# Hybrid encoder step on one core: opening weight pieces all on SyncE's DMA queue, opening token pieces all on ScalarE's

## The chip, the cores and the metric

The program runs on one core of a Trainium2 chip. The metric is device time in microseconds (us) of one execution, median of several runs. Data starts in HBM, and the outputs are written back to HBM inside the measured time.

## The reference

Two streams of tokens (a prompt of 512 frames and 32 frames of a running stream, together 544 columns) go through two layers. Each layer is

```
a_in, a_gate, u, v, q, k, vv, g = jnp.split(x @ w_in, IN_SPLITS, axis=-1)
glu = a_in * jax.nn.sigmoid(a_gate)
y_a = jax.nn.silu(layer_norm(causal_dwconv(conv_ext, conv_w, conv_b), conv_ln_g, conv_ln_b))
y_b = jax.nn.gelu(u, approximate=False) * mixed.reshape(bsz, t_len, SGU_CH)
y_c = o.reshape(bsz, t_len, SB_WIDTH)
merged = (gates[:, :, 0] * (y_a @ w_branch[0])
          + gates[:, :, 1] * (y_b @ w_branch[1])
          + gates[:, :, 2] * (y_c @ w_branch[2]))
x = layer_norm(DN_ALPHA * x + merged @ w_out, ln1_g, ln1_b)
f_gate, f_val = jnp.split(x @ w_up, 2, axis=-1)
f = jax.nn.gelu(causal_dwconv(ffn_ext, ffn_conv_w, ffn_conv_b), approximate=False) * f_val
x = layer_norm(DN_ALPHA * x + f @ w_down, ln2_g, ln2_b)
```

with a model width of 1024, branches of width 512 and a feed-forward width of 2816, in float32. The first thing that is computed is a part of `x @ w_in` of the first layer: the gate half of the GLU, for the first 272 of the 544 columns of `x`. Only this opening is touched by the change.

## The kernel before

**Layout.** Activations lie with channels on the 128 partitions and tokens along the free axis. `xT` holds `x` as 8 tiles of 128 channels by 544 tokens; the tokens are worked on in two halves of 272 columns (`dcol(0)`, `dcol(1)`). Weights stream through a ring of three slots (`raw`, `wh`, `wl`, each 128 x 2048 floats, 1024 KB), in chunks of 256 output columns by all 8 channel tiles.

**Three products for one.** Each float32 operand is split into a high part (float32r, made by ScalarE with a copy: `wh` from `raw`, `xh` from `xT`) and a low part (made by VectorE as a difference: `wl` = `raw` - `wh`, `xl` = `xT` - `xh`). TensorE then does three matmuls for each tile of the product: `xh` by `wh` (line 1629), `xl` by `wh` (line 1634) and `xh` by `wl` (line 1635). `wl` lies over `raw` in memory.

**The ring.** SyncE issues the loads of the ring (line 329), waiting for a slot to come free; ScalarE waits for a load and makes `wh` (line 495), VectorE makes `wl` (line 962), TensorE waits for `lo_full` and computes. The order on each engine is written out by hand.

**The opening.** So that TensorE can begin early, the first chunk of weights and the first half of the tokens come in four pairs of pieces, p = 0 to 3. A weight piece is 512 columns of `raw[0]` (128 rows of 2048 bytes, 256 KB; it holds the weights of channel tiles 2p and 2p+1). A token piece is two channel tiles of `xT` by 272 tokens (256 rows of 1088 bytes, 272 KB). Both go by hardware DMA queues: one belongs to SyncE (the profile calls it q1), the other to ScalarE (q10). Pair p has one piece on each queue, and they change sides with p:

| queue | p = 0 | p = 1 | p = 2 | p = 3 | then |
|---|---|---|---|---|---|
| SyncE, q1 | weights (line 340) | tokens (line 342) | weights (340) | tokens (342) | second chunk in two halves (346), second half of the tokens (357), third chunk (329) |
| ScalarE, q10 | tokens (614) | weights (617) | tokens (614) | weights (617) | nothing more in the opening |

The halves of the second chunk are 512 KB each (128 rows of 4096 bytes), the second half of the tokens is 1088 KB in rows of 1088 bytes, the third chunk is 1024 KB in rows of 8192 bytes.

After its issues ScalarE runs, in this order, for each p: wait for weight piece p, make `wh` of it (line 622), wait for token piece p, make `xh` of it (line 624); then the two halves of `wh[1]` (line 628), then `xh` of the second half of the tokens (line 632). VectorE follows with `wl` (line 923) and `xl` (line 916) of each pair, `wl[1]` (line 930) and four more `xl`. TensorE first does some matmuls on a constant (line 1795), whose result nobody reads, and then, from line 1811 on, for each pair twelve matmuls (two channel tiles, two banks, three products each), waiting for `wl` and `xl` of that pair:

```
for t in range(KT):
    if t % 2 == 0:
        pe.wait_ge(lo_full[s0], c.take(lo_full[s0]))
        pe.wait_ge(x_ready[0], c.take(x_ready[0], 2))
```

Then it takes the second chunk (waiting for its first half at once, and for its second half twelve matmuls later), for the same 272 columns, and after that both chunks for the other 272 columns.

The semaphores `w_first[p]` and `x_first[p]` belong to a piece, not to a queue, so who waits for what is the same whichever queue carries a piece.

Of the kernel before, what the change touches and what calls it, by code (L numbers as in the profile page):

```python
# [34 lines left out]
CHUNK = 2048  # L35
# [77 lines left out]
def trunk(nc, adds, x_in, win, wbr, wout, wup, wdn, par_in, bc_in, sguw_in, kc_in, vc_in, gh_in, fh_in,  # L113
          y_out, k_out, v_out, glu_out, ffn_out, sgu_out):
    with ExitStack() as ctx:
        sems = {}

        def sem(name):
            sems[name] = ctx.enter_context(nc.semaphore(name))
            return sems[name]  # L120
# [4 lines left out]
        def sb(name, shape, dt=F32, at=None):  # L125
            size = 4
            for s in shape[1:]:
                size *= s
            off = at
            if at is None:  # L130
                off = top[0]
                top[0] += (size + 31) // 32 * 32
            return nc.alloc_sbuf_tensor_at(name, shape, dt, offset=off)

        xT = sb("xT", [P, KT, T])
# [4 lines left out]
        raw = [sb(f"raw{s}", [P, CHUNK]) for s in range(SLOTS)]  # L140
# [71 lines left out]
        x_first = [sem(f"x_first{p}") for p in range(4)]  # L212
        w_first = [sem(f"w_first{p}") for p in range(4)]
# [83 lines left out]
        GLU = (2, 0, 3, 1)  # L297
# [6 lines left out]
        def dcol(h):  # L304
            return slice(h * HALF, (h + 1) * HALF)
# [13 lines left out]
        def _(sp):  # L319
# [11 lines left out]
            def flat(ap):  # L331
                return ap.rearrange("a p n -> (a p) n")
# [3 lines left out]
            first, second = (flat(win[bass.ds(GLU[n], 1)]) for n in range(2))  # L336
            for p in range(4):
                cols = slice(p * CHUNK // 4, (p + 1) * CHUNK // 4)
                if p % 2 == 0:
                    sp.dma_start(raw[0][:, cols], first[:, cols]).then_inc(w_first[p], 16)  # L340
                else:
                    sp.dma_start(xT[:, 2 * p:2 * p + 2, dcol(0)], x_in[:, 2 * p:2 * p + 2, dcol(0)]).then_inc(
                        x_first[p], 16)
            for p in range(2):
                cols = slice(p * CHUNK // 2, (p + 1) * CHUNK // 2)
                sp.dma_start(raw[1][:, cols], second[:, cols]).then_inc(w_second[p], 16)
# [136 lines left out]
        def _(act):  # L483
# [125 lines left out]


            for p in range(4):
                cols = slice(p * CHUNK // 4, (p + 1) * CHUNK // 4)
                if p % 2 == 0:
                    act.dma_start(xT[:, 2 * p:2 * p + 2, dcol(0)], x_in[:, 2 * p:2 * p + 2, dcol(0)]).then_inc(
                        x_first[p], 16)
                else:
                    act.dma_start(raw[0][:, cols], win[bass.ds(GLU[0], 1)].rearrange("a p n -> (a p) n")[:, cols]).then_inc(
                        w_first[p], 16)
            for p in range(4):
                cols = slice(p * CHUNK // 4, (p + 1) * CHUNK // 4)  # L620
                act.wait_ge(w_first[p], 16)
# [3 lines left out]
            for p in range(2):  # L625
                cols = slice(p * CHUNK // 2, (p + 1) * CHUNK // 2)
# [1456 lines left out]
```

## Time and profile before

| | us |
|---|---|
| median of 3 runs | 1818.14 |
| lowest and highest | 1816.58, 1818.19 |
| the profiled execution, own time | 1816.95 |
| its span, from first to last instruction | 1815.2 |
| TensorE busy | 1799.5 (99% of the span) |
| VectorE busy | 1134.9 (63%) |
| ScalarE busy | 771.3 (42%) |
| mean granted clock of TensorE | 0.999 of full speed |

The profile follows one execution. Times in its views count from the first instruction of the span; the execution's own time is 1.75 us more than the span. A busy row of TensorE is the time in which a matmul was in flight, and matmuls overlap. In the views PE is TensorE, PEld its weight load, DVE VectorE, ACT ScalarE, POOL GpSimd, SP SyncE, and a q behind the name is the engine's instruction queue, where DMAs are issued. "L622" is line 622.

### The profile page before, as it was taken

The numbers are of one execution on the slowest core, as the hardware profiler recorded it, in microseconds if no ns is written. First come the engines' busy times: TensorE is split into PE (matmuls) and PEld (weight loads), VectorE is DVE, ScalarE is ACT, GpSimd is POOL, SyncE is SP. The second block draws the span as 40 slices with busy tenths as digits, with TensorE's granted clock in tenths as the row PEclk, the third lists the DMA queues.
The fourth block names the chain that finished last, engine by engine and source line by source line (L and its number), as shares of the span: only waits on it lengthen the run. The fifth ranks groups of instructions, "written<-read, shape, count | busy, mean of one in ns | idle before, by whom it ended". The sixth has DMA issues, their size and how long they took to land.

```text
span 1815.2 us, 32909 instructions
## 1 busy us (share of the span) xinstructions
PE 1799.5 (99%) x14362; PEld 1758.0 (97%) x14362; DVE 1134.9 (63%) x1737; ACT 771.3 (42%) x1220; POOL 89.4 (5%) x159
## 2 busy tenths in 40 slices
PE   9999999999999999999999999999999999999997
PEld 9998899999999999999999889999999999999997
DVE  5788677654764444446667886776557644445565
ACT  4245432353553444434542564233544544434343
POOL 0024000000100000000000330000001000000000
PEclk9999999999999999999999999999999999999999
DMA  4521122222222222255425111222231222223544
GB/s 170 191 95 48 36 95 70 82 94 94 95 80 82 94 94 92 68 175 184 165 92 190 72 52 55 72 84 92 82 128 70 70 94 94 92 74 103 177 167 137
DMA packets 36512, 186.02 MB, mean 102 GB/s; under 512 B 7376, under 2 KB 11728, under 8 KB 18192
## 3 DMA queue, kind: packets, MB, share of 16 engines
q1 hardware_dynamic: 34960, 178.37, 29.0%
q10 hardware_dynamic: 1408, 5.54, 0.8%
q8 instruction: 113, 1.85, 0.4%
q14 instruction: 31, 0.25, 0.0%
HBM read 176.75 MB, written 7.15 MB: 101 GB/s over the span
## 4 chain that ended last, share of the span: by engine, by line
PE 96%; DVE 1%; ACT 1%; DMA 1%; issue 1%; ACTq 0%; DVEq 0%
PE acc L1629 29%; PE acc L1634 29%; PE acc L1635 29%; PE score L1703 1%; PE small L1751 1%; PE turned L1730 1%; DMA raw<-win 1%; PE score L1635 1%; PE score L1634 1%; PE score L1629 1%; PE small L1763 1%; PE turned L1787 0%; PE score L1905 0%; DMA raw<-wdn 0%; ACT wh L495 0%
## 5 line engine op out<-in xcount | busy, mean ns | idle before, releaser
L1629 PE MATMUL acc<-xh,wh 128*128 128x272 f32 x2944 | 857.1, 291 | 2.4 <-DVE xl L916 2.4
L1634 PE MATMUL acc<-xl,wh 128*128 128x272 f32 x2944 | 847.5, 288 | 0.0
L1635 PE MATMUL acc<-xh,wl 128*128 128x272 f32 x2944 | 846.7, 288 | 0.0
L1629 PEld LDWEIGHTS acc<-xh,wh 128*128 128x128 f32 x2944 | 554.4, 188 | 17.1 <-issue 14.3
L1634 PEld LDWEIGHTS acc<-xl,wh 128*128 128x128 f32 x2944 | 554.1, 188 | 0.1
L1635 PEld LDWEIGHTS acc<-xh,wl 128*128 128x128 f32 x2944 | 553.1, 188 | 0.0
L962 DVE TENSOR_TENSOR wl<-raw,wh 128x2048 fp32r<-128x2048 f32 (+2 forms) x154 | 318.5, 2068 | 202.0 <-ACT wh L495 201.3
L495 ACT ACTIVATE wh<-raw 128x2048 fp32r<-128x2048 f32 (+2 forms) x174 | 305.1, 1753 | 180.8 <-DMA raw<-wdn 134.1
L1629 PE MATMUL acc<-fhh,wh 128*128 128x272 f32 x704 | 204.2, 290 | 0.6 <-DVE xT L1439 0.6
L1635 PE MATMUL acc<-fhh,wl 128*128 128x272 f32 x704 | 202.6, 288 | 0.0
L1634 PE MATMUL acc<-fll,wh 128*128 128x272 f32 x704 | 202.4, 288 | 0.0
L1167 DVE SCALAR_TENSOR_TENSOR acc<-glu,par,acc 128x574 f32<-128x574 f32 x240 | 180.9, 813 | 0.1
L1497 DVE SCALAR_TENSOR_TENSOR cbuf<-gex,par,cbuf 128x546 f32<-128x546 f32 x44 | 34.5, 785 | 198.0 <-ACT cbuf L842 198.0
L1629 PEld LDWEIGHTS acc<-fhh,wh 128*128 128x128 f32 x704 | 132.6, 188 | 1.0 <-issue 0.8
L1634 PEld LDWEIGHTS acc<-fll,wh 128*128 128x128 f32 x704 | 132.4, 188 | 0.2
L1635 PEld LDWEIGHTS acc<-fhh,wl 128*128 128x128 f32 x704 | 132.4, 188 | 0.0
L748 ACT ACTIVATE tmp<-acc,par 128x272 f32<-128x272 f32 x96 | 46.7, 488 | 195.5 <-PE acc L1635 195.2
L1629 PE MATMUL acc<-mh,wh 128*128 128x272 f32 x256 | 74.9, 292 | 0.0
L1111 DVE TENSOR_TENSOR_SCAN keep<-keep,zero 128x128 f32<-128x128 f32 (+4 forms) x68 | 58.9, 866 | 25.4 <-POOL beta L461 16.9
L1634 PE MATMUL acc<-ml,wh 128*128 128x272 f32 x256 | 73.8, 288 | 0.0
L1635 PE MATMUL acc<-mh,wl 128*128 128x272 f32 x256 | 73.5, 287 | 0.0
L851 ACT ACTIVATE fhh<-tmp 128x272 fp32r<-128x272 f32 x88 | 35.2, 430 | 81.9 <-DVE tmp L1525 42.2
(256 smaller groups left out, 2253.9 us busy)
## 6 DMA issues: line engine op xcount, KB each, us to landing
raw<-win SPq DMA_DIRECT2D x50, 1024.0 KB, 4.9
raw<-wup SPq DMA_DIRECT2D x44, 1024.0 KB, 4.9
raw<-wdn SPq DMA_DIRECT2D x32, 1024.0 KB, 4.9
raw<-wbr SPq DMA_DIRECT2D x24, 512.0 KB, 3.5
raw<-wdn SPq DMA_DIRECT2D x16, 768.0 KB, 4.2
raw<-wout SPq DMA_DIRECT2D x8, 1024.0 KB, 4.9
v_out<-vfm ACTq DMA_DIRECT2D x2, 1088.0 KB, 9.5
k_out<-k ACTq DMA_DIRECT2D x2, 1088.0 KB, 4.7
```

The lines of the kernel that those rows point to most:

```text
L495: A(wh[s][:, 0:n], raw[s][:, 0:n], ACT.Copy).then_inc(hi_full[s], c.up(hi_full[s]))
L748: A(tmp[:, b, :], ps[b][:, 0:HALF], ACT.Sigmoid, bias=col(par, PAR["b_gate"] + 8 * BRANCHES[n] + 2 * i + b % 2)).then_inc(acc_free[b], c.u ...
L851: A(row(fhh[b // 2], 2 * i + b % 2, 0, HALF), tmp[:, b, :], ACT.Copy).then_inc(f_hi, c.up(f_hi))
L962: v.tensor_tensor(wl[s][:, 0:n], raw[s][:, 0:n], wh[s][:, 0:n].bitcast(F32), ALU.subtract).then_inc(lo_full[s], c.up(lo_full[s]))
L1111: v.tensor_tensor_scan(keep[b][:, T - w:T][:, ::-1], keep[b][:, T - w:T][:, ::-1], zero[:, 0:1].broadcast_to([P, w]), 1.0, ALU.mult, ALU.a ...
L1167: v.scalar_tensor_tensor(out=acc[:, m, :], in0=glu_at(m, j), scalar=w, in1=acc[:, m, :], op0=ALU.mult, op1=ALU.add).then_inc(vec, c.up(vec))
L1497: v.scalar_tensor_tensor(out=cbuf[:, m, :], in0=gex[:, m, 1:GEX - 1], scalar=col(par, PAR["fw"] + FT + t), in1=cbuf[:, m, :], op0=ALU.mult ...
L1629: first = mm(out, a, xs[0], start=start, stop=False)
L1634: mm(out, a, xs[1], start=False, stop=False)
L1635: return mm(out, b, xs[0], start=False, stop=stop)
L1703: mm(bs[b][:, 0:w], q[rows, ht, i * P:w], k[rows, ht, 0:w], start=True, stop=True).then_inc(s_full[b], c.up(s_full[b]))
L1730: last = pe.transpose(bt[:, kb * P:(kb + 1) * P], beta[n % 2][part][:, kb * P:(kb + 1) * P], ident[:, :])
```

## The change

SyncE issues the four weight pieces one after another and no token piece; ScalarE issues the four token pieces and no weight piece. Sizes, semaphores and everything behind the opening are as before.

```diff
@@ SyncE
             for p in range(4):
                 cols = slice(p * CHUNK // 4, (p + 1) * CHUNK // 4)
-                if p % 2 == 0:
-                    sp.dma_start(raw[0][:, cols], first[:, cols]).then_inc(w_first[p], 16)
-                else:
-                    sp.dma_start(xT[:, 2 * p:2 * p + 2, dcol(0)], x_in[:, 2 * p:2 * p + 2, dcol(0)]).then_inc(
-                        x_first[p], 16)
+                sp.dma_start(raw[0][:, cols], first[:, cols]).then_inc(w_first[p], 16)
             for p in range(2):
                 cols = slice(p * CHUNK // 2, (p + 1) * CHUNK // 2)
                 sp.dma_start(raw[1][:, cols], second[:, cols]).then_inc(w_second[p], 16)
@@ ScalarE
             for p in range(4):
-                cols = slice(p * CHUNK // 4, (p + 1) * CHUNK // 4)
-                if p % 2 == 0:
-                    act.dma_start(xT[:, 2 * p:2 * p + 2, dcol(0)], x_in[:, 2 * p:2 * p + 2, dcol(0)]).then_inc(
-                        x_first[p], 16)
-                else:
-                    act.dma_start(raw[0][:, cols], win[bass.ds(GLU[0], 1)].rearrange("a p n -> (a p) n")[:, cols]).then_inc(
-                        w_first[p], 16)
+                act.dma_start(xT[:, 2 * p:2 * p + 2, dcol(0)], x_in[:, 2 * p:2 * p + 2, dcol(0)]).then_inc(
+                    x_first[p], 16)
```

On SyncE's queue the opening was, before (raw_55 and raw_56 are the first and second slot of the ring):

```order
L340 DMA raw_55<-win 128x512
L342 DMA xT<-x_in 128x2x272
L340 DMA raw_55<-win 128x512
L342 DMA xT<-x_in 128x2x272
L346 DMA raw_56<-win 128x1024 x2
L357 DMA xT<-x_in 128x8x272
```

and is now:

```order
L339 DMA raw_55<-win 128x512 x4
L342 DMA raw_56<-win 128x1024 x2
L353 DMA xT<-x_in 128x8x272
```

Weight pieces 1 and 3 have come over, token pieces 1 and 3 have gone; what follows them has kept its place. On ScalarE the opening was, before:

```order
L614 DMA xT<-x_in 128x2x272
L617 DMA raw_55<-win 128x512
L614 DMA xT<-x_in 128x2x272
L617 DMA raw_55<-win 128x512
L622 ACT_TABLE_LOAD
L622 ACTIVATE wh_52<-raw_55 128x512
L624 ACTIVATE xh<-xT 128x2x272
```

and is now:

```order
L608 DMA xT<-x_in 128x2x272 x4
L613 ACT_TABLE_LOAD
L613 ACTIVATE wh_52<-raw_55 128x512
L615 ACTIVATE xh<-xT 128x2x272
```

Four issues stand ahead of the first activation as before, and the activations have kept their order.

## Rows read from the trace of the kernel before

**Rows 1.** The page: span, and busy time of TensorE.

```profile
span 1815.2 us, 32909 instructions
PE 1799.5 (99%) x14362; PEld 1758.0 (97%) x14362; DVE 1134.9 (63%) x1737; ACT 771.3 (42%) x1220; POOL 89.4 (5%) x159
```

**Rows 2.** Timeline of the opening, TensorE: start, duration, instruction, idle before and releaser.

```profile
7.28 0.36 PE L1629 MATMUL acc<-xh,wh 128*128 128x272 f32 x1 [1.06 <-DVE xl L916]
...
10.34 0.36 PE L1629 MATMUL acc<-xh,wh 128*128 128x272 f32 x1 [1.30 <-DVE xl L916]
...
13.05 0.29 PE L1629 MATMUL acc<-xh,wh 128*128 128x272 f32 x1
...
13.43 0.29 PE L1629 MATMUL acc<-xh,wh 128*128 128x272 f32 x1
```

**Rows 3.** Timeline of the opening, ScalarE and VectorE.

```profile
8.18 0.63 ACT L622 ACTIVATE wh<-raw 128x512 fp32r<-128x512 f32 x1 [1.88 <-DMA raw<-win]
8.72 0.64 ACT L624 ACTIVATE xh<-xT 128x544 fp32r<-128x544 f32 x1
...
9.46 0.72 DVE L916 TENSOR_TENSOR xl<-xT,xh 128x544 fp32r<-128x544 f32 x1
...
12.36 0.73 DVE L916 TENSOR_TENSOR xl<-xT,xh 128x544 fp32r<-128x544 f32 x1
...
13.29 2.52 DVE L930 TENSOR_TENSOR wl<-raw,wh 128x1024 fp32r<-128x1024 f32 x2 [0.21 <-ACT wh L628]
...
16.48 2.30 ACT L632 ACTIVATE xh<-xT 128x544 fp32r<-128x544 f32 x4 [1.92 <-DMA xT<-x_in]
```

**Rows 4.** By line, first 20 us: issue ns, first and last start, time to landing.

```profile
L340 SPq DMA_DIRECT2D raw<-win x2: 393/426/460, 0.8 to 1.7; - x2
DMA to landing us min/median/max: 4.1/5.7/7.3
L342 SPq DMA_DIRECT2D xT<-x_in x2: 418/596/773, 1.3 to 2.2; - x2
DMA to landing us min/median/max: 6.5/7.6/8.6
L614 ACTq DMA_DIRECT2D xT<-x_in x2: 456/460/465, 0.8 to 1.8; - x2
DMA to landing us min/median/max: 4.8/6.5/8.1
L617 ACTq DMA_DIRECT2D raw<-win x2: 485/690/894, 1.3 to 2.3; - x2
DMA to landing us min/median/max: 6.9/7.8/8.8
```

**Rows 5.** DMA queues by stretch: 0 to 5 us, 6 to 7, 8 to 9, 13 to 14.

```profile
q1 hardware_dynamic: 242, 0.37, 30.5%
q10 hardware_dynamic: 261, 0.27, 17.7%
...
q1 hardware_dynamic: 119, 0.19, 50.5%
q10 hardware_dynamic: 119, 0.15, 50.0%
...
q1 hardware_dynamic: 130, 0.21, 55.0%
q10 hardware_dynamic: 129, 0.21, 54.1%
...
q1 hardware_dynamic: 341, 0.38, 114.6%
```

**Rows 6.** Stretches: length, TensorE busy (and more engines where shown), granted clock, DMA share, GB/s.

```profile
9.04:10.34 1.30, 0.00 (x1) 1.00 1.04 418
...
1805.00:1808.00 3.00, 0.00 (x0) 0.00 (x0) 3.00 (x4) 0.52 (x1) 3.00 (x4) 1.00 0.00 0
1810.00:1812.00 2.00, 0.00 (x0) 0.00 (x0) 1.67 (x3) 1.98 (x5) 0.00 (x0) 0.50 0.54 186
```

## The prediction

> **What bounds the kernel now.** I read the page first: TensorE is busy for 1799.5 us of a span of 1815.2 us [rows 1], so in the whole program only 15.7 us are not matmul time, and whatever the edit does shows only as more or less idle time of TensorE. The edit touches the first 10 us. There I read TensorE's timeline: it waits 1.06 us for the first pair of pieces and 1.30 us for the second, released both times by `xl` of VectorE [rows 2]. From 10.34 us on the timeline of the opening shows no further wait for a piece. **So 2.4 us is all that a better opening could give back**, 0.13% of the time. A later opening, on the other hand, is paid in full: behind it TensorE works without a break, and a microsecond that it starts late moves the end by one.
>
> What is late in the second pair is read from ScalarE and VectorE [rows 3]: `wh` began at 8.18 when weight piece 1 landed, `xh` at 8.72, `xl` at 9.46 (0.72 us), and the matmul at 10.34. From the start of `xh` to the matmul that is **1.62 us**; I use it for every pair. One pair lasts TensorE 12 matmuls at the spacing of its stream, three in 0.38 us (from 13.05 to 13.43) [rows 2], so 1.51 us: with the second pair at 10.34, the third is due at 11.85 and the fourth at 13.36. In the run before, `xl` of the fourth ended at 13.09 [rows 3] and, 0.16 us later like the second's, could be read at 13.25: this pair had 0.1 us to spare.
>
> Landing times follow from issue and time to landing [rows 4], taking the shorter one with the earlier issue. Weights 0 to 3: 4.9, 8.2, 9.0, 11.1. Tokens 0 to 3: 5.6, 7.8, 9.9, 10.8. The two pieces of a pair arrived within 1 us of each other.
>
> **What the queues share.** This decides the case. While both queues had work they moved the same number of packets, not of bytes: 119 and 119 between 6 and 7 us with 0.19 and 0.15 MB, 130 and 129 between 8 and 9 us [rows 5]. A packet here is one row of a piece. A weight piece has 128 rows of 2048 bytes, a token piece 256 rows of 1088 bytes. Before, each queue carried both kinds, 768 rows each, and they kept step. **Now SyncE's queue needs 512 turns for its four weight pieces and ScalarE's 1024 turns for its four token pieces.** After its 512 turns SyncE's queue does not stop: the second chunk (256 rows of 4096 bytes) and the second half of the tokens (1024 rows) follow and go on taking every other turn. So weights come early and tokens late, and a pair is worth only its later piece.
>
> **The sum.** Speeds: about 0.42 MB per us when large and small rows mix (0.42 between 8 and 9 us), 0.38 when all have 1088 bytes (341 packets between 13 and 14 us) [rows 5].
>
> Start: by 5.0 us q1 had moved 242 packets and q10 261 [rows 5], including the tiny ones that signal completion (16 to a finished piece). That is weight piece 0 and some 98 rows of what follows it on q1, and nearly all (about 250 rows) of token piece 0 on q10. Now the 98 rows are weights of 2048 bytes, 0.09 MB more, so this point comes at 5.2 us.
>
> 1. 286 weight rows left, each with one token row: 286 x 3136 bytes = 0.90 MB, 2.1 us, until 7.35. Token piece 1 is through after 262 of these turns, at 7.15.
> 2. 256 rows of 4096 bytes, each with a token row: 5184 bytes a turn, 12.3 ns. Token piece 2 needs 232 more turns: at 10.2. The phase ends at 10.5.
> 3. The last 232 rows of token piece 3 against rows of the second half, 2176 bytes a turn: 0.50 MB at 0.38, 1.3 us, until 11.85.
>
> These are times for the average of the 16 engines; a piece lands with its slowest one. The same bookkeeping for the order before gives 6.1 for weight piece 1, 7.8 for token piece 2 and 8.8 for piece 3; they landed at 8.2, 9.9 and 10.8 to 11.1, so 2.1 us behind. I add 2.1: **token pieces 1, 2, 3 land at 9.25, 12.3 and 13.95** in place of 7.8, 9.9 and 10.8.
>
> TensorE: by then the matching `wh` is made, so `xh` starts on landing and the pair can start 1.62 us later. Second pair 10.9 (was 10.34). Third: due at 12.4, possible at 13.9. Fourth: due at 15.4, possible at 13.95 + 1.62 = 15.6 (was 13.36). **The opening ends 2.2 us later.**
>
> The first pair costs nothing: its weights land as before, token piece 0 by 0.2 us later, and the second pair is late in any case. Issuing costs nothing: four issues per engine before and after, 0.4 to 0.9 us each on either engine [rows 4]. Next late would be the second chunk: `wh[1]` stands behind token piece 3 on ScalarE. VectorE's `xl` of it would end at 15.4, and the two halves of `wl[1]` last 2.52 us [rows 3]: from 15.65 to 18.2. TensorE wants the first half at 17.1 (ready 16.9) and the second at 18.6: covered, by 0.2 and 0.4 us. If the cover failed it would cost tenths. The second half of the tokens was taken at 16.48 [rows 3], moves no more bytes ahead of it than before, and is wanted after 23 us: covered.
>
> Bounds of the unknown cost, how far the tokens fall behind. From below: not at all, or a slight gain (first rival). From above: q10 served only when q1's opening is empty; all of this had landed before ScalarE took the second half of the tokens at 16.48 [rows 3], so token piece 3 lands by 16.4, the fourth pair starts at 18.0, and the loss is 4.7 us. I take 2.2, from the equal packet counts, the nearest rows there are.
>
> Against the profiled execution's own 1816.95 this gives 1819.2. That execution was 1.2 us under the median of the three runs, 1818.14; against the median it is **1820.3**. A measurement of this kernel can tell some 0.2% (3.6 us) from no change, so the forecast is a small loss that counts as no change.
>
> **Rivals.**
>
> *The order is kept (chance 0.18).* If an engine serves one queue's whole share of a piece before it turns to the other, pieces alternate as issued: w0, x0, w1, x1, and so on. Then token piece 1 lands at 8.2 and weight piece 1 ahead of it; `xh` starts at 8.2 in place of 8.72, and the second pair at 9.8. The third is held by token piece 2 at 9.9: 9.9 + 1.62 = 11.5 against 11.85, and the fourth follows. Gain 0.3 us: 1817.8. For it speaks that the landings before came in just such an order; against it, that row-by-row turns give the same order when the queues carry mixed pieces, and that 0.19 MB against 0.15 MB at equal counts needs no more than turns by row. The counts over a whole us cannot exclude it. Here a rule of the Trainium skill bears on the change, "DMA: Bandwidth & Descriptors", section "Queues, rings and completion order": an engine goes round the queue rows and drains a whole packet, typically 9 to 17 descriptors, before it switches. Taken so, an engine's share of a piece would be about one turn, and the sum would be this rival's; the rows here count equal numbers of rows, which both readings allow.
>
> *ScalarE's queue is nearly starved (chance 0.12, the other side).* Something beyond equal turns, such as large rows of the second chunk holding the engines, keeps tokens back until SyncE's opening is through. Price 4.7 us: 1822.8, slower by 0.26%. It decides from the point where token piece 3 lands after 15.4 us (fourth pair 3.6 us late). Against it: between 0 and 5 us q10 moved even more packets than q1 [rows 5].
>
> *The clock falls in the longer waits.* The longest wait would be about 1.9 us. In the wait of 1.30 us the granted clock stayed 1.00; at the end TensorE idled through 1805 to 1808 us still at 1.00 and had 0.50 only in 1810 to 1812 [rows 6]. I give it 0.03; twelve matmuls at half speed would cost 1.5 us more, so three pairs make it 4.5 us on top: 1824.8.
>
> **How the numbers follow.** Forecast 0.67, with a range of its own of +1.0 to +3.4 us. Range over the cases: 1817.0 to 1822.9, from the first rival less some scatter to the starved queue. Faster by over 0.2% needs more than the whole idle time of the opening: 0.02. Slower by over 0.2%: the starved queue, the clock and the upper edge of the forecast, 0.16. Within: 0.82.
>
> **What would show it.** Right: weight piece 3 landing before 9.5 us and token piece 3 at 13 to 15; waits of `xh` for the DMA of tokens where ScalarE now waits for weights; TensorE's waits in the opening summing to about 4.6 us against 2.4; q10 still active between 11 and 13 us. Wrong: tokens landing at the old times (the first rival), or a wait of TensorE at the second chunk.

## The result, and the profile after

| | before | after |
|---|---|---|
| median of 22 runs each, us | 1818.01 | 1819.99 |
| lowest, highest, us | 1816.26, 1818.78 | 1818.40, 1824.13 |
| ratio of the two | | 1.0014, 95% interval 1.0008 to 1.0021 |
| profiled execution: own time, span, us | 1816.95, 1815.2 | 1820.09, 1818.4 |

The medians are 1.98 us apart, which is 0.11%. The ratio, 0.14%, is not that of the medians; it stands nearer to the means, which are 2.6 us apart. At 2% the verdict is "same". The interval excludes a ratio of one, and its upper end touches the 0.2% that I had named as the limit of what can be told.

The times of one kernel fall into groups. Before they lie around 1816.7 and around 1818.2; after, around 1818.6, 1819.9 and 1821.9. The lowest groups are 1.9 us apart. What makes the groups is taken up at the end of the experiments.

The page of the changed kernel, against [rows 1]:

```profile
span 1818.4 us, 32909 instructions
PE 1801.5 (99%) x14362; PEld 1759.8 (97%) x14362; DVE 1134.4 (62%) x1737; ACT 771.0 (42%) x1220; POOL 89.7 (5%) x159
```

The timeline of TensorE in the opening, against [rows 2]. Every first matmul of a pair now has a wait before it:

```profile
7.43 0.36 PE L1620 MATMUL acc<-xh,wh 128*128 128x272 f32 x1 [1.17 <-DVE xl L907]
...
9.48 0.37 PE L1620 MATMUL acc<-xh,wh 128*128 128x272 f32 x1 [0.30 <-DVE xl L907]
...
11.54 0.36 PE L1620 MATMUL acc<-xh,wh 128*128 128x272 f32 x1 [0.31 <-DVE xl L907]
...
15.05 0.36 PE L1620 MATMUL acc<-xh,wh 128*128 128x272 f32 x1 [1.77 <-DVE xl L907]
```

The second pair starts at 9.48 in place of 10.34: 0.9 us **earlier**. The third starts at 11.54 (before at 11.92). The fourth starts at 15.05; before, it started at 13.43 [rows 2], where the prediction had calculated 13.36. The fifth, the first of the second chunk, starts at 16.64 in place of 14.95, and that is the loss of the opening: **1.69 us**. The waits sum to 3.5 us, against 2.4. The start is later by more than the waits grew, for two reasons that the rows show: a wait is counted only from the end of the last matmul (0.29 us, while matmuls follow each other every 0.126), and the first two matmuls behind a wait are 0.20 us apart.

ScalarE in the same stretch, against [rows 3]:

```profile
7.08 0.63 ACT L613 ACTIVATE wh<-raw 128x512 fp32r<-128x512 f32 x1 [0.63 <-DMA raw<-win]
7.85 0.66 ACT L615 ACTIVATE xh<-xT 128x544 fp32r<-128x544 f32 x1
...
9.91 0.66 ACT L615 ACTIVATE xh<-xT 128x544 fp32r<-128x544 f32 x1 [0.40 <-DMA xT<-x_in]
10.47 0.62 ACT L613 ACTIVATE wh<-raw 128x512 fp32r<-128x512 f32 x1
13.42 0.66 ACT L615 ACTIVATE xh<-xT 128x544 fp32r<-128x544 f32 x1 [2.33 <-DMA xT<-x_in]
```

Weight piece 3 was worked on at 10.47; then ScalarE waited 2.33 us for token piece 3, the last on its own queue. From its `xh` at 13.42 to the matmul at 15.05 are 1.63 us. The landings, from the times by line (issue, first and last start; time to landing), against [rows 4]:

```profile
L339 SPq DMA_DIRECT2D raw<-win x4: 393/420/748, 0.8 to 2.2; - x4
DMA to landing us min/median/max: 4.3/6.5/7.9
L608 ACTq DMA_DIRECT2D xT<-x_in x4: 465/490/777, 0.8 to 2.3; - x4
DMA to landing us min/median/max: 5.0/7.3/11.1
```

The last weights land at 2.2 + 7.9 = 10.1, the last tokens at 2.3 + 11.1 = 13.4. Token pieces 1 and 2, by ScalarE's rows above, are there at 7.85 or just before and at 9.91: **hardly later than before (7.8 and 9.9)**. Only piece 3 is late, by 2.6 us (13.4 against 10.8).

Packets by queue, against [rows 5], in the stretches 5 to 6 us, 8 to 9, 9 to 10 and 10 to 11:

```profile
q10 hardware_dynamic: 191, 0.19, 54.5%
q1 hardware_dynamic: 85, 0.15, 46.3%
...
q1 hardware_dynamic: 102, 0.31, 77.7%
q10 hardware_dynamic: 104, 0.10, 28.0%
...
q1 hardware_dynamic: 89, 0.29, 75.7%
q10 hardware_dynamic: 85, 0.09, 27.3%
...
q1 hardware_dynamic: 84, 0.31, 76.5%
q10 hardware_dynamic: 86, 0.09, 25.8%
```

From 8 us on the counts are equal and the bytes three to one: the second chunk's rows of 4096 bytes against token rows of 1088. That is the mechanism of the forecast. It holds in far shorter stretches too. In the ten stretches of 0.2 us from 8.6 to 10.6 us the two counts never differ by more than 2; from 9.0 to 9.2 us they are

```profile
q1 hardware_dynamic: 18, 0.06, 76.1%
q10 hardware_dynamic: 17, 0.02, 26.7%
```

With 16 DMA engines, that is about one row of each queue per engine. Between 5 and 6 us the mechanism does not hold: ScalarE's queue took more than twice as many rows as SyncE's. The kernel before had shown this already, in a stretch that stands between two of [rows 5], 5 to 6 us, with tokens on SyncE's queue and weights on ScalarE's:

```profile
q1 hardware_dynamic: 171, 0.19, 55.9%
q10 hardware_dynamic: 108, 0.19, 50.3%
```

One more difference stands far behind the opening. These are TensorE's stretches 219 to 223 us, before and then after (length, busy, granted clock, DMA share, GB/s):

```profile
219.00:223.00 4.00, 4.00 (x34) 1.00 0.00 0
```

```profile
219.00:223.00 4.00, 4.00 (x22) 0.57 0.00 0
```

For some 3.4 us the granted clock was at its lower level (1.2 instead of 2.4 GHz), with TensorE busy throughout; 12 fewer matmuls fit into these 4 us, at 0.126 us each 1.5 us lost. The spans differ by 3.2 us: 1.7 from the opening and 1.5 from here. Matmul by matmul (14362 in each profile) the change is 1.66 us behind from 50 us to 200, 3.07 from 250 to 860, and 3.16 at the end. Whether the second part belongs to the change is looked at in two of the runs below.

### The profile page after: what moved, and what is told of

Same layout as the page of the kernel before. It is cut to its first block, busy times and chain, and to the rows that moved or that the text cites. A ratio compares the mean times of both kernels' runs of the same rounds, so it can differ in the third digit from the quotient of the medians.

```text
span 1818.4 us, 32909 instructions
## 1 busy us (share of the span) xinstructions
PE 1801.5 (99%) x14362; PEld 1759.8 (97%) x14362; DVE 1134.4 (62%) x1737; ACT 771.0 (42%) x1220; POOL 89.7 (5%) x159
## 4 chain that ended last, share of the span: by engine, by line
PE 96%; DVE 1%; DMA 1%; ACT 1%; issue 1%; ACTq 0%; DVEq 0%
PE acc L1620 29%; PE acc L1625 29%; PE acc L1626 29%; PE score L1694 1%; PE small L1742 1%; PE turned L1721 1%; DMA xT<-x_in 1%; PE score L1626 1%; PE score L1625 1%; PE score L1620 1%; PE small L1754 1%; PE turned L1778 1%; PE score L1896 0%; DMA raw<-wdn 0%; ACT wh L491 0%
```

## The experiments

**Theory A**: the queues take turns row by row, and token piece 3 is late because the rows of the second chunk, behind the short list of weight rows on SyncE's queue, take every other turn. **Rival B**: four pieces of short rows in one queue are slow in themselves. All edits are shown against the changed kernel. The times are medians; the ratio is not theirs, but compares all the runs, and its 95% interval follows in brackets.

### The mirrored version

```diff
@@ SyncE
-                sp.dma_start(raw[0][:, cols], first[:, cols]).then_inc(w_first[p], 16)
+                sp.dma_start(xT[:, 2 * p:2 * p + 2, dcol(0)], x_in[:, 2 * p:2 * p + 2, dcol(0)]).then_inc(
+                    x_first[p], 16)
@@ ScalarE
-                act.dma_start(xT[:, 2 * p:2 * p + 2, dcol(0)], x_in[:, 2 * p:2 * p + 2, dcol(0)]).then_inc(
-                    x_first[p], 16)
+                cols = slice(p * CHUNK // 4, (p + 1) * CHUNK // 4)
+                act.dma_start(raw[0][:, cols], win[bass.ds(GLU[0], 1)].rearrange("a p n -> (a p) n")[:, cols]).then_inc(
+                    w_first[p], 16)
```

> The queues trade places: the four token pieces go by SyncE's queue, with the second chunk behind them, and the four weight pieces by ScalarE's. Theory A (queues take turns row by row; in the change the large rows of the second chunk, which stand behind the short list of weight rows, take every other turn from token piece 3): ScalarE's queue is empty after 512 turns and SyncE's then runs alone, so nothing overtakes the tokens. Token piece 3 lands at 10.5 to 11.3 us (13.4 in the change), the fourth pair of TensorE starts at 12.5 to 13.1 (15.05 in the change, 13.36 before), time 0.3 to 0.8 us under the kernel before. Rival B (four token pieces of short rows in one queue are slow in themselves, whatever is beside them): token piece 3 lands at 13 us or later and the time is as with the change, +2 us.

Median of 10 runs 1817.26 against 1818.21 before, ratio 0.9996 (0.9986 to 1.0005). The landings of its tokens by line:

```profile
L339 SPq DMA_DIRECT2D xT<-x_in x4: 435/458/696, 0.8 to 2.3; - x4
DMA to landing us min/median/max: 4.9/6.7/7.8
```

Token piece 3 lands at 10.1, earlier than expected, and the timeline marks one wait in the opening. The first pair and the fourth:

```profile
7.69 0.36 PE L1622 MATMUL acc<-xh,wh 128*128 128x272 f32 x1 [0.55 <-DVE xl L909]
...
12.49 0.29 PE L1622 MATMUL acc<-xh,wh 128*128 128x272 f32 x1
```

The fourth pair starts 0.94 us ahead of the kernel before (13.43). All tokens are on one queue with the same short rows, and the last is 3.3 us earlier than in the change: rival B falls.

### The second chunk by ScalarE's queue

```diff
@@ SyncE
-            for p in range(2):
-                cols = slice(p * CHUNK // 2, (p + 1) * CHUNK // 2)
-                sp.dma_start(raw[1][:, cols], second[:, cols]).then_inc(w_second[p], 16)
@@ ScalarE, behind the token pieces
+            for p in range(2):
+                cols = slice(p * CHUNK // 2, (p + 1) * CHUNK // 2)
+                act.dma_start(raw[1][:, cols], win[bass.ds(GLU[1], 1)].rearrange("a p n -> (a p) n")[:, cols]).then_inc(
+                    w_second[p], 16)
```

> The change, but the two halves of the second chunk are issued by ScalarE behind its token pieces. Behind the weights SyncE's queue now has the second half of the tokens (rows of 1088 bytes). Theory A: a turn costs token piece 3 about 5.7 ns instead of 12.3, so it lands at 10.5 to 11.5 and the fourth pair starts near 12.8; but the second chunk, behind it, lands later, at 13.5 to 15.5 (11.7 to 13.5 in the change), and TensorE's next wait may stand there: time between 1 us under and 1 us over the kernel before. Rival B: token piece 3 stays at 13 us or later, fourth pair at 15.

1819.08 (10 runs) against 1818.21, ratio 1.0006 (0.9996 to 1.0015). ScalarE and TensorE:

```profile
11.93 0.66 ACT L616 ACTIVATE xh<-xT 128x544 fp32r<-128x544 f32 x1 [0.32 <-DMA xT<-x_in]
...
13.64 1.06 ACT L620 ACTIVATE wh<-raw 128x1024 fp32r<-128x1024 f32 x1 [1.05 <-DMA raw<-win]
```

```profile
12.07 0.36 PE L1621 MATMUL acc<-xh,wh 128*128 128x272 f32 x1 [0.32 <-DVE xl L908]
16.10 0.36 PE L1621 MATMUL acc<-xh,wh 128*128 128x272 f32 x1 [0.79 <-DVE wl L922]
```

Token piece 3 lands at 11.9, 1.5 us earlier than in the change but 0.4 later than expected; the fourth pair follows the third without a wait at 13.65, and TensorE waits next for the first half of the second chunk (0.79 us), of which ScalarE makes `wh` from 13.64 on. The wait has moved, as theory A said. The edit has a price that the expectation left out: ScalarE issues two more transfers ahead of its first activation (until 4.65 us, in the change 3.15), and the first pair starts at 8.10 in place of 7.43.

### Weight rows of 1024 bytes

```diff
-                sp.dma_start(raw[0][:, cols], first[:, cols]).then_inc(w_first[p], 16)
+                for half in range(2):
+                    at = slice(p * 512 + half * 256, p * 512 + half * 256 + 256)
+                    sp.dma_start(raw[0][:, at], first[:, at]).then_inc(w_first[p], 16)
@@
-                act.wait_ge(w_first[p], 16)
+                act.wait_ge(w_first[p], 32)
```

> The change, but each weight piece goes as two transfers of 256 columns, so its rows have 1024 bytes and the four pieces have 1024 rows, as many as the tokens; SyncE issues four transfers more. Theory A: equal numbers of rows keep the queues in step as before: weight pieces land later than in the change (piece 3 at 10.5 to 11.5 instead of about 10), token piece 3 lands at 10.8 to 11.8 and the fourth pair starts at 12.6 to 13.6; time within 1 us of the kernel before. Rival B: token piece 3 at 13 us or later; time +2 us or more.

1817.70 (10 runs) against 1818.21, ratio 0.9999 (0.9990 to 1.0008). Token piece 3 landed at 2.3 + 7.3 = 9.6, earlier than either theory said. Now the weights are late, and the first and second pair with them:

```profile
8.03 0.36 PE L1622 MATMUL acc<-xh,wh 128*128 128x272 f32 x1 [1.33 <-DVE xl L909]
10.49 0.36 PE L1622 MATMUL acc<-xh,wh 128*128 128x272 f32 x1 [0.70 <-DVE xl L909]
```

The fourth pair followed without a wait at 13.58, 0.15 us later than before and inside the range of theory A. The counts by queue from 5 to 6 and from 8 to 9 us:

```profile
q10 hardware_dynamic: 243, 0.25, 71.9%
q1 hardware_dynamic: 96, 0.09, 27.1%
...
q1 hardware_dynamic: 314, 0.29, 84.1%
q10 hardware_dynamic: 97, 0.09, 25.4%
```

With rows of almost equal length the queues did *not* keep step from 5 to 7 us: the tokens, 256 rows to a transfer, again took more than two rows for one of weights, 128 to a transfer. That speaks against the bytes of a row as what slows the weights in this phase, and equal turns by row do not describe it. (SyncE's eight issues last until past 5 us; this run does not separate that from the length of the rows.) From 8 to 9 us ScalarE's queue moved the last 97 of its 1088 packets, so unequal counts say nothing there. The tokens were through before the first row of the second chunk moved, so no long row passed them: with theory A, that is why they landed so early, but no run here tests it apart.

### Token piece 3 by SyncE, ahead of the second chunk

```diff
@@ SyncE, behind the weight pieces
+            sp.dma_start(xT[:, 6:8, dcol(0)], x_in[:, 6:8, dcol(0)]).then_inc(x_first[3], 16)
@@ ScalarE
-            for p in range(4):
+            for p in range(3):
                 act.dma_start(xT[:, 2 * p:2 * p + 2, dcol(0)], x_in[:, 2 * p:2 * p + 2, dcol(0)]).then_inc(
```

> The change, but token piece 3 is issued by SyncE, behind the weights and ahead of the second chunk: 768 rows on each queue ahead of it, as before. Theory A: token pieces 1 and 2 land as in the change (7.8 and 9.9) or a little earlier, piece 3 at 10.3 to 11.3, the fourth pair starts at 12.5 to 13.1, time 0.3 to 0.8 us under the kernel before. Rival B: three pieces of short rows in one queue are still slow: piece 2 or 3 later than 12 us, time at least 1 us over the kernel before.

1818.19 (10 runs) against 1818.21, ratio 1.0000 (0.9991 to 1.0010). Token piece 3 landed at 3.0 + 7.7 = 10.7, but piece 2 at 10.2, 0.3 us later than in the change, and that set the third pair at 11.86 and the fourth at 13.43: level with before, not better. Moving this one piece takes back the whole loss; the gain that I expected on top did not come.

### SyncE holds the second chunk back

```diff
+            sp.wait_ge(x_first[3], 16)
             for p in range(2):
                 cols = slice(p * CHUNK // 2, (p + 1) * CHUNK // 2)
                 sp.dma_start(raw[1][:, cols], second[:, cols]).then_inc(w_second[p], 16)
```

> The change, but SyncE waits until token piece 3 has landed before it issues the second chunk, the second half of the tokens and the rest: the competitors behind the weights are gone. Theory A (token piece 3 is late by the turns that the second chunk takes): it lands at 10.0 to 11.3 us instead of 13.4, and the fourth pair starts by 13.0. The second chunk then lands later than 13 us and TensorE waits for it; the total may be 1 to 3 us over the kernel before, for that reason. Rival B (token piece 3 is late by its own queue): 12.5 us or later.

1820.46 (10 runs) against 1817.01, ratio 1.0015 (1.0006 to 1.0024).

```profile
L609 ACTq DMA_DIRECT2D xT<-x_in x4: 470/490/842, 0.8 to 2.3; - x4
DMA to landing us min/median/max: 4.9/7.3/8.2
```

```profile
11.55 0.36 PE L1621 MATMUL acc<-xh,wh 128*128 128x272 f32 x1 [0.30 <-DVE xl L908]
17.17 0.36 PE L1621 MATMUL acc<-xh,wh 128*128 128x272 f32 x1 [2.35 <-DVE wl L922]
```

Without competitors the last of four token pieces on ScalarE's queue lands at 10.5 in place of 13.4: **the transfers behind the weights cost it 2.9 us.** The fourth pair follows at 13.15 without a wait, and the price moves to the second chunk (2.35 us). The time is further from before than expected by its median (3.45 us), not by its mean (2.7); behind the wait the profile holds a stretch at half clock, which the expectation had not counted.

### The second chunk with rows of 2048 bytes

```diff
-                sp.dma_start(raw[1][:, cols], second[:, cols]).then_inc(w_second[p], 16)
+                for half in range(2):
+                    at = slice(p * 1024 + half * 512, p * 1024 + half * 512 + 512)
+                    sp.dma_start(raw[1][:, at], second[:, at]).then_inc(w_second[p], 16)
@@
-                act.wait_ge(w_second[p], 16)
+                act.wait_ge(w_second[p], 32)
```

> The change, but the second chunk goes as four transfers with rows of 2048 bytes instead of two with rows of 4096. Theory A (a turn is a row, so the price of a turn is the length of the other queue's row): fewer bytes pass token piece 3, some 256 rows at 7.5 ns instead of 12.3, so it lands 0.7 to 1.4 us earlier than in the change, at 12.0 to 12.7 us, and the fourth pair starts at 13.6 to 14.3. If turns went by bytes or by whole transfers, the row length would not matter: 13.2 to 13.6.

1817.93 (10 runs) against 1817.01, ratio 1.0002 (0.9993 to 1.0011). Counts from 8 to 9 and from 9 to 10 us, then TensorE's fourth pair:

```profile
q1 hardware_dynamic: 141, 0.26, 66.5%
q10 hardware_dynamic: 139, 0.14, 40.0%
...
q1 hardware_dynamic: 143, 0.26, 68.0%
q10 hardware_dynamic: 137, 0.14, 39.5%
```

```profile
13.81 0.36 PE L1622 MATMUL acc<-xh,wh 128*128 128x272 f32 x1 [0.32 <-DVE xl L909]
```

Same bytes, shorter rows: token piece 3 lands at 2.3 + 9.8 = 12.1, 1.3 us earlier, and the fourth pair at 13.81 is 1.24 us earlier, both inside the forecast of theory A. The counts are still one for one, now at about 140 each per us instead of 85. The landing rules out turns by bytes. It does not rule out turns by whole transfers, as the expectation has it, because a transfer here carries half the bytes too; against those stand the counts, since 128 rows against 256 would be one for two. From 8 us on **a turn is one row, and its price is the length of the other queue's row.** The page of the Trainium skill cited in the prediction ("DMA: Bandwidth & Descriptors", "Queues, rings and completion order") has turns of typically 9 to 17 descriptors. The measurement decides otherwise: the counts of the change agree within 2 in every 0.2 us, in which an engine moves about one row of each queue.

### Pair 0 as before, the rest mirrored

```diff
@@ SyncE
-                sp.dma_start(raw[0][:, cols], first[:, cols]).then_inc(w_first[p], 16)
+                if p == 0:
+                    sp.dma_start(raw[0][:, cols], first[:, cols]).then_inc(w_first[p], 16)
+                else:
+                    sp.dma_start(xT[:, 2 * p:2 * p + 2, dcol(0)], x_in[:, 2 * p:2 * p + 2, dcol(0)]).then_inc(
+                        x_first[p], 16)
```

with the counterpart on ScalarE.

> The mirrored version, but with pair 0 as before (weights by SyncE, tokens by ScalarE): SyncE carries weight piece 0 and token pieces 1 to 3, ScalarE token piece 0 and weight pieces 1 to 3. By theory A the first pair starts at 7.3 instead of 7.69 us and the others are no later than in the mirrored version; with no wait between the pairs the opening ends up to 0.4 us earlier than there: 1.0 to 1.6 us under the kernel before. If the first weight piece is not what starts the mirrored version late, the first pair stays at 7.6 or later and nothing is gained over it.

1817.12 (11 runs) against 1817.01, ratio 0.9998 (0.9989 to 1.0007). The first pair started at 7.43, earlier than in the mirrored version, as expected. The rest is a miss, and a useful one: the second pair was back at 10.34 and the fourth at 13.44, as in the kernel before.

```profile
8.19 0.63 ACT L622 ACTIVATE wh<-raw 128x512 fp32r<-128x512 f32 x1 [1.74 <-DMA raw<-win]
```

Weight piece 1 stands behind token piece 0 on ScalarE's queue again and is taken at 8.19 as before (8.18); behind weight piece 0 it was taken at 7.08 in the change and at 7.25 in the mirrored version. This is the part of the change that helps: 1.1 us for weight piece 1, and 0.9 for the second pair.

### The mirrored version again

> The mirrored version once more, unchanged, with more rounds: its opening was 1.1 us shorter than before's in one profile (no wait between the pairs), and its median 0.95 us lower, with an interval that includes no change. Theory A: 0.7 to 1.3 us under the kernel before again. If the first figure was scatter: within 0.4 us of it.

1817.24 (11 runs) against 1817.01, ratio 0.9998 (0.9989 to 1.0007). Its opening was again shorter, second pair at 9.74, then no wait: fourth at 12.82, 0.6 us ahead of before. The medians do not confirm a gain: they moved by -0.95 and +0.23. But a median jumps by 1.6 us when it passes from one group of times to the other. The lowest of its runs, 1815.39 and 1815.81, lie 0.8 and 0.5 us under the lowest of before beside them (1816.15, 1816.31); here the lower group (five runs) lies 0.5 us under that of before, and so does the upper. Matmul by matmul the two profiles of the mirrored version are 0.80 and 0.61 us ahead of the first profile of before from 50 us to 860. So a gain of half a microsecond fits everything, but the intervals do not show one.

### The change and the kernel before, once more

> The change once more, unchanged, for a second profile: the first one held 3.4 us at half clock in the middle of the program (219 to 223 us), which the profile before did not. If the opening is the whole effect and such stretches come by chance: fourth pair at 14.8 to 15.3 us again; a span 1.5 to 2.0 us over 1815.2 if the profile has no such stretch, and some 1.5 us more for each that it has. If the change itself brings the stretch: it is there again near 219 us.

1818.73 (10 runs) against 1816.87, ratio 1.0010 (1.0000 to 1.0019). Page, fourth pair, and the stretch that had been slow:

```profile
span 1816.7 us, 32909 instructions
```

```profile
15.13 0.36 PE L1620 MATMUL acc<-xh,wh 128*128 128x272 f32 x1 [1.70 <-DVE xl L907]
```

```profile
219.00:223.00 4.00, 4.00 (x33) 1.00 0.00 0
```

The same opening, no slow stretch, and a span of 1816.7: 1.5 us over the 1815.2 of before, with a fourth pair 1.70 us later.

> The kernel before, unchanged, for a second profile. By chance it may hold one or more stretches of 3.4 us at half clock; then its span is some 1.5 us over 1815.2 for each, with the fourth pair at 13.3 to 13.5 us all the same. If only the change brought such stretches: none, and a span within 0.5 us of 1815.2.

One run, 1816.60, span 1814.9, second pair at 10.19, fourth at 13.29, no such stretch. Against this profile the change's second one is 1.84 us later at the fourth pair and 1.8 us longer. So I did not see a stretch in a profile of the kernel before. They were elsewhere in other versions: near 210 us with the short weight rows, near 219 with the second chunk by ScalarE, and at 1110 us in the version with pair 0 as before, whose opening from the second pair on equals that of before:

```profile
1109.00:1113.00 4.00, 4.00 (x25) 0.57 0.00 0
```

Read against the times, the profiles sort the groups. Twelve executions were profiled. Five had a time above the lowest group of their kernel (1820.09 of the change, 1819.44 with the second chunk by ScalarE, 1818.82 with the short weight rows, 1820.39 with the second chunk held back, 1819.41 with pair 0 as before), and each of the five holds one such stretch. The other seven lie in the lowest group and hold none. I sorted them after the fact, but there is no exception. The version with pair 0 as before is longer than the first profile of before by 2.5 us; 1.5 are the stretch, and 1.0 came near 900 us, for a reason that I did not find.

## Why the prediction was right, and where it was not

The forecast was +2.2 us (+1.0 to +3.4 as its own range), 1820.3 in all; measured are +2.0 by the medians of 22 runs, +2.6 by their means, +1.9 in 10 more, and 1819.99. Sign, size and the piece that decides were right. Two steps on the way were not, and part of the agreement is luck. So is part of the 1820.3: its base, 1818.14, was the median of three runs and lies in the upper group of the kernel before, and the median after happens to lie one group up too.

**What bounds the kernel**: confirmed. The opening lost 1.7 us, the spans without a stretch at half clock differ by 1.5 us (1.8 between the second profiles), and what the opening lost stood unchanged until 860 us. TensorE's waits in the opening grew by 1.2 us, not by the 2.2 of the forecast, and the last weights landed at 10.1, not before 9.5; these two signs failed. The others came: tokens at 13.4, two waits of `xh` for tokens, and ScalarE's queue moving 60 packets from 11 to 12 us and 13 from 12 to 13.

**Step 1 of the sum (turns by row from 5.2 us on) failed.** It had token piece 1 landing at 9.25 and, with step 2, piece 2 at 12.3. They came at about 7.8 and at 9.9, so the second and third pair started at 9.48 and 11.54 where I had 10.9 and 13.9. Between 5 and 6 us the tokens took 191 rows against 85 of weights; I had taken the equal counts of 6 to 9 us for the whole opening, though the row for 0 to 5 us already had more packets on q10, and 5 to 6 us had 171 against 108. The run with short weight rows speaks against row length as the reason (243 against 96). Both are near turns by whole transfers, 256 rows against 128, which was the first rival's mechanism, but that was not tested by itself. It held for the first part of the opening only: the change has 151 against 115 from 6 to 7 us and 143 against 125 from 7 to 8. Why it gives way stays open.

**Steps 2 and 3 put the long rows beside the wrong piece.** The sum had the second chunk's rows pass token piece 2 and left piece 3 against rows of 1088 bytes, 1.65 us from landing to landing (12.3 to 13.95). Measured are 3.5 us (9.9 to 13.4). By 8 us ScalarE's queue had moved 740 packets, and piece 3 starts behind 816 (three pieces of 256 rows and 16 small packets each); while it moved, SyncE's queue moved 0.29 to 0.34 MB per us, the long rows. So piece 2 came 2.4 us earlier than calculated and piece 3 took 1.9 us longer, and the two errors almost cancel: 13.95 predicted, 13.4 measured. **That is luck in the working.** It is not all luck: the sum had SyncE's queue at 1000 rows when the last token row had gone, and by 12 us, when ScalarE's queue had 13 of its 1088 packets left, SyncE's had moved 1039 packets, not far from them.

The mechanism itself, long rows of the second chunk in every other turn, is shown three ways: hold them back and piece 3 lands at 10.5, halve their length and it lands at 12.1, put the tokens on the queue that they stand behind and it lands at 10.1. The fourth pair is bound by its own last piece; of the 2.2 us, the opening brought 1.69.

**What I costed at nothing**: the issues, rightly. The cover of the second chunk, rightly: VectorE made its halves from 15.06 to 17.42, and TensorE's timeline has no wait for them.

**The rivals.** "The order is kept" gave the landings of pieces 1 and 2 and missed the last. It had a gain of 0.3 us; the second pair alone gained 0.9, because weight piece 1 no longer stood behind a token piece. "Nearly starved" would have needed piece 3 after 15.4. "The clock falls in the longer waits" did not happen in the opening of the change: its longest wait, 1.77 us, left the granted clock at 1.00. It fell elsewhere, without a wait of that length before it. In the run that held the second chunk back, 0.50 did follow on a wait of 2.35 us.

**The spread** was wider after (5.7 us) than before (2.5 us). The stretches at half clock, 1.5 us each, have the size of the steps between the groups of times, and in the twelve profiles they separate the groups without exception. Whether the change makes them more frequent is not shown. In the first 22 runs it had more times above the lowest group than before (17, against 14), some of them two steps up, which makes the 2.6 us of the means out of the 1.9 between the lowest groups; in the 10 later runs it had not (3 of 10, against 4 or 5 of 13).

## What to carry to other kernels

Two DMA queues of one core that feed one consumer have to be balanced by how many rows stand ahead of each needed piece, not by bytes alone; and a queue whose list is short does not fall idle, it goes on with what stands behind, at the cost of the other. So put the transfers that can wait behind the *longer* list of rows (the mirrored version, last tokens at 10.1 us) and not behind the shorter one (the change, 13.4). For the first microseconds of a program this count is not enough: there the queues shared otherwise. And if times come in groups, compare group with group: a median moves by the step between them for reasons that have nothing to do with the edit. And if TensorE works without a break behind the opening, read the last piece first: a second pair 0.9 us earlier was worth nothing with the fourth 1.6 us late.

## What I had not expected of the hardware

- In the first microseconds two busy queues did not share by rows: 191 against 85 (5 to 6 us), and 243 against 96 with rows of nearly equal length. From 8 us on, while both had work, they did: 85 against 89, and 139 against 141.
- TensorE's granted clock fell to half for some 3.4 us in the middle of work. In the profile of the change the 4 us before held the last small matmuls of the attention for the running stream, then ordinary ones, with TensorE busy in every view. In the run that held the second chunk back the stretch came 0.8 us after its long wait (2.35 us, until 17.17), from 18 us on:

```profile
18.00:21.00 3.00, 3.00 (x16) 0.50 0.91 373
```

Each such stretch costs about 1.5 us, as much as the whole effect studied here, so a single profile of each kernel would have put this change at 3.2 us instead of 2.
